# A two-block forward pass: the S5 rotation, sums and scans go through PSUM, and 24 modulation slabs leave TensorE's front

**Profiler page.** The page is one execution under the profiler, slowest core; times in us unless marked ns, Lnnn a source line. Parts: engine busy times, 40 slices in busy tenths (PEclk is TensorE's granted clock), DMA queues, the critical chain, the costliest instruction groups (busy, mean ns, idle before and its releaser), DMA issues. The chain is left out here.

```text
span 3432.6 us, 27009 instructions
## 1 busy us (share of the span) xinstructions
PE 2592.8 (76%) x10283; PEld 1785.4 (52%) x10283; DVE 2540.2 (74%) x2570; ACT 838.3 (24%) x802; POOL 1114.3 (32%) x654
## 2 busy tenths in 40 slices
PE   9999999616051500035658999999999999999999
PEld 4444774202020200012226888788788788888887
DVE  5998757889999999986776786779666544444565
ACT  2002331100000110000003333455433443333333
POOL 6550008787877688876560000000000000000000
PEclk9999999857585855558778999999999999999999
DMA  8895569999999999999997997455656555555775
GB/s 289 305 326 193 179 232 409 401 422 419 422 419 417 407 422 422 421 422 422 422 421 261 325 323 269 136 167 165 217 191 246 171 191 189 187 192 185 269 266 186
DMA packets 326004, 1023.37 MB, mean 298 GB/s; under 512 B 33784, under 2 KB 34312, under 8 KB 259212
## 3 DMA queue, kind: packets, MB, share of 16 engines
q1 hardware_dynamic: 251996, 484.97, 41.4%
q0 software_dynamic: 73904, 537.04, 37.8%
HBM read 1015.08 MB, written 6.86 MB: 298 GB/s over the span
## 5 line engine op out<-in xcount | busy, mean ns | idle before, releaser
L408 DVE TENSOR_TENSOR slab_low<-ring,slab_high 128x2048 fp32r<-128x2048 f32 x220 | 504.3, 2292 | 490.2 <-ACT slab_high L401 490.1
L401 ACT CAST slab_high<-ring 128x2048 fp32r<-128x2048 f32 x284 | 542.2, 1910 | 893.1 <-PE bank L387 716.3
L2051 POOL DMA_INDIRECT pool<-in_peer_u,pool x237 | 491.3, 2073 | 294.9 <-DVE pool L1775 185.5
L1825 DVE CUSTOM_DVE_ANT_0 pool<-pool,nat 128x2048 f32<-128x2048 f32 x234 | 532.6, 2291 | 43.7 <-DMA pool<-in_peer_u,pool 42.3
L385 PE MATMUL bank<-slab_high,left_high 128*128 128x512 f32 x1408 | 551.8, 392 | 9.1 <-DVE res L1863 4.2
L386 PE MATMUL bank<-slab_low,left_high 128*128 128x512 f32 x1408 | 549.5, 390 | 0.0
L387 PE MATMUL bank<-slab_high,left_low 128*128 128x512 f32 x1408 | 549.4, 390 | 0.0
L2624 PE MATMUL bank<-pool,causal 128*128 128x512 f32 x296 | 191.4, 807 | 426.9 <-ACT causal L2266 323.0
L1836 DVE SCALAR_TENSOR_TENSOR res<-pool,res 128x2048 f32<-128x2048 f32 x169 | 397.3, 2351 | 105.6 <-DMA pool<-in_peer_v,pool 91.8
L2051 POOL DMA_INDIRECT pool<-in_peer_v,pool x242 | 396.9, 1640 | 210.4 <-PE bank L2624 107.0
L2624 PEld LDWEIGHTS bank<-pool,causal 128*128 128x128 f32 x296 | 74.3, 262 | 543.0 <-issue 377.2
(11 more groups left out here) (647 smaller groups left out, 3407.5 us busy)
## 6 DMA issues: line engine op xcount, KB each, us to landing
ring<-in_w_in SPq DMA_DIRECT2D x141, 1024.0 KB, 5.2
ring<-in_w_ffn_in SPq DMA_DIRECT2D x88, 1024.0 KB, 5.0
ring<-in_w_ffn_out SPq DMA_DIRECT2D x44, 1024.0 KB, 5.2
nat<-in_w_ada SPq DMA_DIRECT2D x68, 512.0 KB, 5.6
ring<-in_w_out SPq DMA_DIRECT2D x32, 1024.0 KB, 5.1
left_scratch<-in_w_ada SPq DMA_DIRECT2D x60, 512.0 KB, 5.7
ring<-in_w_ada SPq DMA_DIRECT2D x23, 1024.0 KB, 6.6
pool<-in_w_ada SPq DMA_DIRECT2D x9, 1024.0 KB, 8.4
```

Of the source, the lines that this page charges most:

```text
L401: nc.scalar.copy(high[:, n % PARTS], ring[:, g % SLOTS]).then_inc(high_done, 1)
L408: eng.tensor_tensor(dst, ring[:, g % SLOTS], high[:, n % PARTS].bitcast(F32), ALU.subtract)\
L1825: v.tensor_tensor_reduce(out=row, in0=row, in1=nat[:, t, :], scale=1.0, scalar=0.0, op0=ALU.mult, op1=ALU.add, accum_out=actv[:, t, m:m + ...
L2051: g.indirect_dma_start(dst, None, a[table][0], bass.IndirectOffsetOnAxis(idx[:, t, n:n + 1], 0))\
```

**Starting point.**

| | before |
|---|---|
| median of the runs | 3428.97 us |
| span of the profiled execution | 3432.6 us |
| TensorE busy | 2592.8 us, 76% |
| VectorE busy | 2540.2 us, 74% |
| ScalarE busy | 838.3 us, 24% |
| GpSimd busy | 1114.3 us, 32% |

**Computes.**

```
# S5, for each of 64 groups of 64 states: a complex linear recurrence over the tokens
xr, xi = einsum(u, bbr), einsum(u, bbi)
s_t = a * s_(t-1) + x_t                       # a = mag * exp(i*theta)
y = einsum(sr, c_re) - einsum(si, c_im) + d * u
# modulation of the second block
mod = silu(c) @ w_ada + b_ada                 # 2048 x 12288, six vectors of 2048
shift1, scale1, gate1, shift2, scale2, gate2 = split(mod, 6)
h = rms_norm(x, norm1_gain) * (1 + scale1) + shift1
x = x + gate1 * mixing(h)                     # y = sum_i sigmoid(gate_i) * (o_i @ w_br_i); y @ w_out
h = rms_norm(x, norm2_gain) * (1 + scale2) + shift2
x = x + gate2 * swiglu(h)
```

**Change tried.** Rotation, sums and scans: the second rotation product is written back into its PSUM bank, the two additions become one pair per bank with PSUM as operand and destination, and the scans read PSUM and write `turned`. A bank is now free for the next chunk's inputs after the scans, and before it was after the rotation.

Modulation: rows 0 to 5 (three pairs) are summed on VectorE in the front, rows 6 and 7 on TensorE there, rows 8 to 15 beside the PEER layer. Rows 16 to 19 (`scale2`) are 32 pieces that GpSimd's queue loads and VectorE adds beside the last gates, the branches and `w_out_2`; four small products fold them, and they go through HBM to all partitions. One buffer of gates that this takes over is read back later, into the place of the first.

```diff
-        ROWS_S5 = 12
-        ROWS_DVE = 4
+        ROWS_S5 = 8
+        ROWS_DVE = 6
...
-        PER_CHUNK = (3, 3, 3, 3, 3, 2, 2, 3)
-        piece_home = [h % 8 if h < AT_ONCE else (6, 7, 0, 1)[(h - AT_ONCE) % 4] for h in range(PIECES)]
+        PER_CHUNK = (5, 5, 5, 5, 5, 5, 4, 4)
+        piece_home = [h % 8 if h < AT_ONCE else (6, 7, 0, 1, IN_RES)[(h - AT_ONCE) % 5] for h in range(PIECES)]
...
-        FOLD_AT = {6: 0, 23: 1}
+        FOLD_AT = {7: 0, 16: 1, 23: 2}
...
                         for b in range(TC):
                             x = view(ps[b][:, :], [2, T])
                             v.tensor_tensor(turned[:, :, b, :], x, bc(tab[:, 0, b, :], 1, [P, 2, T]), ALU.mult)
-                            last = v.tensor_tensor(scanned[:, :, b, :], x, bc(tab[:, 1, b, :], 1, [P, 2, T]), ALU.mult)
-                        last.then_inc(s_rot, 1)
-                        dve.wait_ge(s_rot, c + 1)
-                        v.tensor_tensor(turned[:, 0], turned[:, 0], scanned[:, 1], ALU.add)
-                        then(v.tensor_tensor(turned[:, 1], turned[:, 1], scanned[:, 0], ALU.subtract))
+                            last = v.tensor_tensor(x, x, bc(tab[:, 1, b, :], 1, [P, 2, T]), ALU.mult)
+                        then(last)
+                        for b in range(TC):
+                            re, im = ps[b][:, T:2 * T], ps[b][:, 0:T]
+                            v.tensor_tensor(re, turned[:, 0, b, :], re, ALU.add)
+                            last = v.tensor_tensor(im, turned[:, 1, b, :], im, ALU.subtract)
+                        then(last)
                         for b in range(TC):
                             mag = prm[:, 2, TC * c + b:TC * c + b + 1].to_broadcast([P, T])
                             for i in range(2):
-                                last = v.tensor_tensor_scan(scanned[:, i, b, :], mag, turned[:, i, b, :], 0.0, ALU.mult, ALU.add)
-                        then(last)
+                                last = v.tensor_tensor_scan(turned[:, i, b, :], mag, ps[b][:, (1 - i) * T:(2 - i) * T], 0.0,
+                                                            ALU.mult, ALU.add)
+                        last.then_inc(s_rot, 1)
+                        dve.wait_ge(s_rot, c + 1)
...
-        sg = [view(pool[:, at_:at_ + 3 * TT * NB], [3, TT, NB]) for at_ in (0, 3 * TT * NB, T2_at)] + [last_gates]
+        sg = [view(pool[:, at_:at_ + 3 * TT * NB], [3, TT, NB]) for at_ in (0, 3 * TT * NB, 0)] + [last_gates]
...
+        scale_after = [39] + [n for n in range(40, 47) for _ in range(2)] + [47] + list(range(48, 64, 2)) + [63]
+        scale_after += list(range(64, 71))
...
-                gate_loads(sp, 44)
+                gate_loads(sp, B0 + 6)
+                sp.wait_ge(s_free_bank, 3)
                 read_back(2)
...
+            @block.gpsimd
+            def _(g):
+                for h in range(SCALE_PIECES):
+                    pair, k = divmod(h, KD)
+                    if scale_before[h] >= 0:
+                        g.wait_ge(s_ad, PIECES_FROM + scale_before[h] + 1)
+                    elif scale_home[h] == 2:
+                        g.wait_ge(s_spill, 16 * SPILLED)
+                    c0_ = (FIRST_BRANCH + 2 * pair) * NB
+                    g.dma_start(scale_homes[scale_home[h]], w_ada[k * P:(k + 1) * P, c0_:c0_ + 2 * NB])\
+                     .then_inc(scale_landed(h)[0], 16)
...
+                def scale_pieces(n):
+                    for h in range(SCALE_PIECES):
+                        if scale_after[h] == n:
+                            pair, k = divmod(h, KD)
+                            part, c, into = scale_homes[scale_home[h]], condition[:, k:k + 1], scale_sums[pair]
+                            dve.wait_ge(*scale_landed(h))
+                            if k == 0:
+                                ins = v.tensor_scalar(into, part, c, None, ALU.mult)
+                            else:
+                                dve.wait_ge(s_ad, PIECES_FROM + h)
+                                ins = v.scalar_tensor_tensor(into, part, c, into, ALU.mult, ALU.add)
+                            ins.then_inc(s_ad, 1)
...
+                    if m == 11:
+                        dve.wait_ge(s_moved, moved_from + 16 * OB)
+                        dve.wait_ge(s_at, 3)
+                        v.tensor_tensor(scale_stage, scale_stage, ps[5][:, :], ALU.add).then_inc(s_mba, 1)
```

More of the change, by code:

```diff
@@ L203, in build @@
         FIRST_FFN = ROWS - OB
-        ROWS_MIX = FIRST_FFN - FIRST_LATER
+        ROWS_MIX = 8
+        FIRST_BRANCH = FIRST_LATER + ROWS_MIX
+        assert FIRST_FFN - FIRST_BRANCH == OB == 4
         ADA_BEFORE = [x * 4 * ROWS_PE // (3 * SC) for x in range(3 * SC + 1)]
@@ L528, in build @@
         nat_homes = [nat_[:, i * 2 * NB:(i + 1) * 2 * NB] for i in range(4)]
-        home_at = left_homes[0:2] + nat_homes + left_homes[2:4]
+        home_at = left_homes[0:2] + nat_homes + left_homes[2:4] + [res_[:, 0:2 * NB]]
+        IN_RES = len(home_at) - 1
         PIECES, AT_ONCE = ROWS_DVE // 2 * KD, 10
-        PER_CHUNK = (3, 3, 3, 3, 3, 2, 2, 3)
-        piece_home = [h % 8 if h < AT_ONCE else (6, 7, 0, 1)[(h - AT_ONCE) % 4] for h in range(PIECES)]
+        PER_CHUNK = (5, 5, 5, 5, 5, 5, 4, 4)
+        piece_home = [h % 8 if h < AT_ONCE else (6, 7, 0, 1, IN_RES)[(h - AT_ONCE) % 5] for h in range(PIECES)]
         before_piece = [max([x for x in range(h) if piece_home[x] == piece_home[h]], default=-1) for h in range(PIECES)]
         chunk_pieces = [AT_ONCE + sum(PER_CHUNK[:c]) for c in range(SC + 1)]
-        pair_sum = row[:, 16:24, :].rearrange("p r q -> p (r q)")
+        pair_sums = [row[:, 16:24, :].rearrange("p r q -> p (r q)"), res_[:, 2 * NB:4 * NB]]
         s_pl = [sem(f"modulation_piece_landed{i}") for i in range(len(home_at))]
         s_pd, s_fold = sem("modulation_pieces_added"), sem("modulation_pairs_folded")
-        FOLD_AT = {6: 0, 23: 1}
+        FOLD_AT = {7: 0, 16: 1, 23: 2}
         assert chunk_pieces[-1] == PIECES and len(FOLD_AT) == ROWS_DVE // 2 and row.shape[1] == 24
@@ L545, in build @@
         over_x = Places(res_)
-        scanned, out_re = over_x.take(2, TC, T), over_x.take(2, TC, T)
+        over_x.take(4 * NB)
+        out_re = over_x.take(2, TC, T)
         over_x = Places(res_)
@@ L641, in piece @@
                         sp.wait_ge(s_pd, before_piece[h] + 1)
+                    elif piece_home[h] == IN_RES:
+                        sp.wait_ge(s_cbt, 4)
                     sp.dma_start(home_at[piece_home[h]], w_ada[k * P:(k + 1) * P, pair * 2 * NB:(pair + 1) * 2 * NB])\
@@ L660, in _ @@
                 for c in range(SC):
[L661 to L665, removed]
+                    lo, hi = chunk_pieces[c:c + 2]
+                    for i in range(per_chunk):
+                        for h in range(lo + (hi - lo) * i // per_chunk, lo + (hi - lo) * (i + 1) // per_chunk):
+                            piece(h)
+                        stream_on(sp, S0 + c * per_chunk + i, S0 + c * per_chunk + i + 1)
             @block.gpsimd
@@ L844, in fold_pair @@
                             last = nc.tensor.matmul(ps[5][32 * i:32 * i + 32, :], one_column[:, 31 - r:63 - r],
-                                                    pair_sum[:, i * NB:(i + 1) * NB], start=False, stop=False)
+                                                    pair_sums[pair % 2][:, i * NB:(i + 1) * NB], start=False, stop=False)
                         last.then_inc(s_fold, 1)
@@ L854, in projection @@
                                    j == 0, j == 3)
+                        if x in FOLD_AT:
+                            fold_pair(FOLD_AT[x])
                         for n in range(ADA_BEFORE[x], ADA_BEFORE[x + 1]):
                             r, j = divmod(n, 4)
-                            if x in FOLD_AT and n == ADA_BEFORE[x + 1] - 1:
-                                fold_pair(FOLD_AT[x])
                             modulate_slab(pe, place_of["ada", ROWS_DVE + r, j], ROWS_DVE + r, j, 5, n == 0,
@@ L983, in pieces @@
                         pair, k = divmod(h, KD)
-                        part, c, into = home_at[piece_home[h]], spread[:, k, 31:32], pair_sum
+                        part, c, into = home_at[piece_home[h]], spread[:, k, 31:32], pair_sums[pair % 2]
                         dve.wait_ge(*piece_landed(h))
                         if k == 0:
-                            if pair:
-                                dve.wait_ge(s_fold, pair)
+                            if pair >= 2:
+                                dve.wait_ge(s_fold, pair - 1)
                             ins = nc.vector.tensor_scalar(into, part, c, None, ALU.mult)
@@ L1123, in s5 @@
                             for i in range(2):
-                                last = v.tensor_tensor_scan(scanned[:, i, b, :], mag, turned[:, i, b, :], 0.0, ALU.mult, ALU.add)
-                        then(last)
+                                last = v.tensor_tensor_scan(turned[:, i, b, :], mag, ps[b][:, (1 - i) * T:(2 - i) * T], 0.0,
```

(93 more changed lines are left out.)

**Forecast.** The prediction took TensorE and VectorE as both full in the S5 stage, with VectorE deciding after the change: 14 to 20 us shorter, against 0 to 4 us for late pieces and added products. Likeliest 3412 us, range 3402 to 3424.

**Effect.** The edit hardly moved the run time (+0.37%).

The changed kernel takes 3444.62 us (median of 5 runs, 3442.72 to 3446.6), the kernel before 3430.05 us beside it: a ratio of 1.0037, 95% interval 1.0027 to 1.0048. It is slower by 0.37%, and the forecast was faster.

The account below looks back on a forecast made before the run.

Parts of the forecast that it names:

- VectorE decides: S5 stage: VectorE loses somewhat less work than TensorE, so it sets the stage's length, 14 to 20 us shorter.
- its own net for VectorE: S5 stage: 20.5 us of added pieces against savings in scans and additions, leaving VectorE about 13 to 17 us less.
- about 21 had been forecast for the slabs: S5 stage: TensorE loses 24 slabs, taken at 0.9 us each, so about 21 us leave it.
- the scans' input to PSUM: S5 stage: the 64 scans, reading PSUM, cost about 42 us and not 63.0, 21 less.
- The 64 short additions: S5 stage: they replace two wide additions, at 0.35 to 0.45 us each, saving some 12 to 16 us.
- fit into its idle time if they land in time: Beside the branches: 32 pieces, about 41 us, fill VectorE's idle time; 0 to 4 us allowed for late pieces and added products.
- The forecast's strongest way to the other side: Scans keep waiting for GpSimd, VectorE gains nothing net in the front, late pieces hold up low parts: about 3440 us.

**Why the prediction was wrong.**

**The main cause: the order of the loads in SyncE's queue.** The forecast was 3412 us (3402 to 3424); the changed kernel took 3444.62 us. The change took slabs from TensorE in the S5 front and gave VectorE pieces (512 KB of `w_ada` that it scales and adds), as meant, but it issued each piece behind a slab whose slot was not free yet. With the pieces of each chunk issued ahead of its slabs, as the kernel before had them, and nothing else touched, the kernel took 3422.85 us, and the S5 block ended (the first load behind it was issued) at 291.9 us in place of 309.8. The changed kernel's order made VectorE wait 35.1 us for pieces, against 8.5 in the other order, and TensorE 8.4 us before the last chunk's outputs and 7.9 us before the last fold.

**The step that failed.** The prediction worked the front out from busy times, "VectorE decides: the stage gets 14 to 20 us shorter" (its own net for VectorE was 13 to 17), and took for granted that a piece is there when VectorE comes to it. The stage got 5.2 us longer. The new loop stood in the change's own code, and the slots tell when it bites: slabs are issued four ahead, and from the 25th slab beside the chunks on, four slots are used and not six, so a piece is issued only when TensorE has finished a slab of the very chunk whose pieces VectorE is adding. With the pieces first, the block ended 12.8 us earlier than in the kernel before, a little under the 14 to 20 us of the forecast, and the time came into its range. Even there VectorE did not decide: from 160 to 200 us it was busy for 37.03 of 40 us and TensorE for 39.64.

**What TensorE gained was about right.** On TensorE, from the inputs of the fourth chunk to those of the eighth, it took 111.4 us before (149.97 to 261.33), 27.8 a chunk, and 101.9 after (150.21 to 252.13), 25.5 a chunk: about 19 us over eight chunks. From the kernel with the rewrite of rotation, sums and scans alone (309.0 us) to the one with all the front's changes and the pieces first (291.9 us) the block ends 17.1 us earlier; about 21 had been forecast for the slabs.

**What VectorE gained was right, and more.** The prediction moved the scans' input to PSUM so that they would no longer be slowed beside GpSimd: forecast 42 us for 64 and not 63.0, measured 37.3 for 63. Each takes 0.66 us, and the eight of a chunk 4.73, as their ends overlap. Before, the eight took 8.9 us in the six chunks whose scans ran beside GpSimd, and 4.77 in the first and the last, where it had stopped; after, 4.73 in every chunk. The 64 short additions were put at 0.35 to 0.45 us and took 0.42. The Trainium skill, page "SBUF — State Buffer", section "Who interferes with whom", says that a VectorE instruction with two SBUF inputs contends with GpSimd's reads, and one with at most one SBUF input does not (outside its faster two-port modes). The trace agrees: a scan's mean fell from 1053 to 664 ns while GpSimd built the same tables (it was busy for 4.62 of the 4.70 us of one chunk's scans).

**Unpriced: the bank held through the scans.** The next inputs may enter a bank only after the scans, where before the rotation was enough. The prediction gave this no term. With the rewrite alone the kernel took 3438.79 us, 1.0016 of the kernel before, and the block ended 4.3 us later: TensorE waits 4.6 us once and was full otherwise, so VectorE's shorter chunks bring nothing by themselves. Moving the second chunk's inputs one slab back moved that wait to the third chunk (4.4 us) and gained 1.7 us of block end.

**The late pieces cost a little more than allowed.** The 32 pieces beside the gates, the branches and `w_out_2` "fit into its idle time if they land in time", said the prediction, with 0 to 4 us allowed. Loading and adding only 2 of the 32 gave back about 5 us, beside the slow front (3439.26 us) and beside the repaired one (3417.92 us); in the profiled runs the stretch from ahead of the pieces to the end is 4.0 to 5.7 us longer with them. From 2440 to 2480 us the DMA goes from 261 to 347 GB/s, a share of 0.93, and TensorE's busy time falls from 37.65 to 35.78 us: the first pieces are loaded while two buffers of gates are read back and slabs arrive. Between 2170 and 2700 us ScalarE then waits 6.6 us for slabs, and 0.8 us with 2 of the 32; TensorE waits 7.9 us for VectorE's low parts, and 4.8 us with 2. One such wait can be followed: a slab is 3.23 us late for ScalarE, VectorE waits 4.82 us for ScalarE's high part, and TensorE 1.74 us for the low part, at 2472 us. So late slabs are part of it; how much of the 5 us is the loads and how much VectorE's adds was not tried.

**The sum.** In the profiled runs the block ends at 304.7 us before. The rewrite alone adds 4.3, the other changes of the front take 17.1, and the interleaved order gives 17.9 back: 309.8 (successive differences, which add up by construction). The profiled run is 12.2 us longer after: 5.2 at the block end, 4.2 behind the transposes ahead of the late pieces, and 2.9 between, which was not followed further. The forecast's strongest way to the other side, 3440 us, was near in time but mostly wrong in cause: the scans did run free of GpSimd, and the late pieces brought only about 5 us.

**What to carry to other kernels.**

When work moves to another engine, follow its data too: in a queue that issues in order, a load stands behind every wait of the loads ahead of it, so place it by when its consumer needs it, ahead of loads that wait for slots. When two engines are both full, relief for one shows nothing until the other has it too; and when a buffer is held for longer, look for the one wait at the start that then shifts the whole stage.

**What the runs showed of the hardware that was not expected.**

A wait cost TensorE more than its length here. Behind the 8.4 us wait, 16 output matmuls took 1.93 us after, against 1.07 us for the same 16 in the kernel with the pieces first, where no wait came ahead of them:

```profile
286.09 1.93 PE L841 MATMUL bank<-res,pool 128*32 128x256 f32 x16 [8.41 <-DVE pool L1109]
```

```profile
279.22 1.07 PE L841 MATMUL bank<-res,pool 128*32 128x256 f32 x16
```

The granted clock over those 16 (286.0 to 288.1 us) was 0.50, the lower of its two levels, 1.2 and not 2.4 GHz, and 1.00 with the pieces first. The same shows behind the 7.9 us wait before the last fold: the next block's first 16 transposes took 3.67 us after, against 1.97 us with the pieces first. The granted clock was 0.78 from 310 to 324 us, and 1.00 in the same work with the pieces first; behind it the two kernels are 21.0 us apart (a small sum starts at 321.88 and 300.92 us), 3 us more than at the block's end.

```profile
310.14 3.67 PE L2336 MATMUL bank<-ident,nat 128*128 128x128 f32 x16
```

```profile
292.11 1.97 PE L2336 MATMUL bank<-ident,nat 128*128 128x128 f32 x16
```

The Trainium skill, page "TensorE: Matmul & The Clock Gate", Part 1, says that this clock is gated by how busy TensorE has been, and the trace agrees: the clock was low behind these waits, and full at the same places with the pieces first, where neither wait stood.

VectorE's additions with an SBUF operand and a PSUM operand, written back to PSUM, took 0.42 us for 128x256, and the rotation product written in place in PSUM 0.69 us for 128x512, against 0.68 us for the one written to SBUF: writing to PSUM cost next to nothing here.
